# A two-layer decoder with product-key experts: ten row buffers, gelu groups of two rows, a wider spread of the mixer

### What does this kernel compute?

```python
def compress(kv, pe, w1, w2):            # keys and values; w1 is 2048 x 256
    blocks = kv[:, cmp_idx] + pe[None, None, :, None, :]
    flat = jnp.moveaxis(blocks, 3, 2).reshape(B, n_cmp, Hkv, NSA_CMP_BLOCK * dh)
    return jax.nn.gelu(flat @ w1) @ w2
...
def peer_ffn(x, w_q, sub_keys, u, v):    # u and v: 16384 experts x 1024
    ...
    def block(xb):                       # 128 tokens
        q = (xb @ w_q).reshape(PEER_BLOCK, PEER_HEADS, 2, PEER_D_KEY // 2)
        s = jnp.einsum('thpd,pnd->thpn', q, sub_keys)
        ...                              # top 16 experts of 16384, for each of 8 heads
        g = jax.nn.softmax(top_s, axis=-1)
        act = jax.nn.gelu(jnp.einsum('td,thkd->thk', xb, u[expert]))
        return jnp.einsum('thk,thkd->td', g * act, v[expert])
```

### Which lines change?

The row buffers go from 12 to 10. The gelu argument, tanh and weights are made for 2 rows at a time (128 x 2) in place of 4. The sum of a row stands 10 ticks behind its dot product in place of 14. GpSimd issues the gather of v of row m ahead of that of u of row m + 5, and not behind it. Of the value compression weights (2 MB a layer) the first half is loaded once a layer, with those of the keys, and kept for both blocks; the second half goes through the ring as before. In the mixer the gate products go at 2 per 3 ticks (3 per 4 before), the query products of the first head at 4 a tick and the other 112 at 9 per 4 ticks (before: 64 and 64, both at 4 a tick). Key scores come 8 ticks later. In the last step VectorE takes four of the last twelve sums.

```diff
@@ -30,11 +30,11 @@
 N_EXPERTS = N_KEYS * N_KEYS
 UNITS = STEPS * PH
 NDIAG = 4
-GROUP = 4
-ROWS = 12
+GROUP = 2
+ROWS = 10
 DVE_ROWS = (2, 5, 8, 11, 14)
 LEAD = 5
-SUM_AT = 14
+SUM_AT = 10
 GELU_C, GELU_S = 0.044715, 0.7978845608028654
 
 
@@ -95,19 +95,21 @@
 
 WSLOTS = 5
 SLOT_W = 2 * 1040
-L_SMALL, L_CMP, L_OUT, L_Q = 0, 16, 34, 38
-L_GATE = (12, 19, 24, 29)
-L_BR = (18, 23, 28, 33)
-LOADS = 46
+L_SMALL, L_CMP, L_OUT, L_Q = 0, 16, 33, 37
+L_GATE = (12, 18, 23, 28)
+L_BR = (17, 22, 27, 32)
+LOADS = 45
 
 
 TICKS = 256
-KEYS_AT = 16
+KEYS_AT = 24
 HP_FROM = TOPK * PH * (STEPS - 1) + 4
 
 
 def by_vector(n):
-    return n // (TOPK * PH) < STEPS - 1 and n % TOPK in DVE_ROWS
+    if n // (TOPK * PH) < STEPS - 1:
+        return n % TOPK in DVE_ROWS
+    return n >= TOPK * UNITS - 12 and n % 3 == 0
 
 
 SUMS_DVE = [sum(by_vector(m) for m in range(n + 1)) for n in range(TOPK * UNITS)]
@@ -138,7 +140,7 @@
     gate, br = [], []
     t = e + 1
     for i in range(4):
-        gate.append(spread(16, t, 3, 4))
+        gate.append(spread(16, t, 2, 3))
         if i == 0:
             out["cmp"] = max(e + 18, gate[0][-1] + 1)
         ready = (out["cmp"] + 8, out["cmp"] + 28, e + 12 + HP * (SLC0 - 1) + 14, e + 12 + HP * (HEADS - 1) + 12)[i]
@@ -150,7 +152,8 @@
     out["mT"] = t + 1
     out["out"] = spread(16, t + 5, 2, 1)
     out["x"] = out["out"][-1] + 1
-    q = spread(64, out["x"] + 8, 4, 1) + spread(64, 242, 4, 1)
+    q = spread(16, out["x"] + 8, 4, 1)
+    q += spread(112, q[-1] + 1, 9, 4)
     out["q"] = [q[16 * h:16 * h + 16] for h in range(PH)]
     return out
 
@@ -163,9 +166,10 @@
 C1 = C0 + 7
 T_NORM2 = TK["x"] + 2
 FIRST = TK["q"][0][15] + 1 - TICKS
+SECOND = TK["q"][1][15] + 1 - TICKS
 EARLY = 10
 assert TK["out"][-1] < T_NORM2 and T_NORM2 + 5 < TK["q"][0][0] and TK["q"][0][15] < TICKS - 64 + KEYS_AT
-assert TK["q"][3][15] < 242 and TK["q"][7][15] < TICKS + TK["gain1"] - EARLY
+assert TK["q"][7][15] < TICKS + TK["hT0"] - 1 - EARLY
 assert H0 + HP * (HEADS - 1) + 10 <= TK["mT"]
 
 
@@ -209,7 +213,7 @@
         hn = sb("hn", [P, 2, D])
         hT = sb("hT", [P, KC, P])
         rows = sb("rows", [P, ROWS, D])
-        w1k = sb("w1k", [P, 16, CMP_HID])
+        w1k = sb("w1k", [P, 24, CMP_HID])
         diag = sb("diag", [P, NDIAG, P])
         wring = sb("wring", [P, WSLOTS, SLOT_W])
 
@@ -425,8 +429,6 @@
                 eng.wait_ge(ex_full, s + 1)
             elif n in L_BR:
                 eng.wait_ge(pmm_full, JOBS * s + J_GATE + 4 * L_BR.index(n) + 4)
-            elif n == L_CMP:
-                eng.wait_ge(cmp_used, 2 * s + 2)
             elif n < L_GATE[1]:
                 eng.wait_ge(aux_full, AUX[s]["cmp_raw"] + 1)
             else:
@@ -505,16 +507,16 @@
                     chunk(s, L_SMALL + 4, w_in, D)
                     if s % NB == 0:
                         if l:
-                            sp.wait_ge(cmp_used, 2 * NB * l - 1)
-                        sp.dma_start(w1k[:, :, :], nsa_w1_k[l].rearrange("(k p) c -> p k c", p=P)).then_inc(k_landed, 16)
+                            sp.wait_ge(cmp_used, NB * l)
+                        sp.dma_start(w1k[:, 0:16, :], nsa_w1_k[l].rearrange("(k p) c -> p k c", p=P)).then_inc(k_landed, 16)
+                        sp.dma_start(w1k[:, 16:24, :],
+                                     nsa_w1_v[l].rearrange("(k p) c -> p k c", p=P)[:, 0:8, :]).then_inc(k_landed, 16)
                     chunk(s, L_SMALL + 8, w_in, 2 * D, SLOT_W // 2)
                     for i in range(4):
                         chunk(s, L_GATE[i], w_in, SMALL + BRANCH_GATE[i] * D)
                         if i == 0:
-                            for q in range(2):
-                                n = L_CMP + q
-                                load(s, n, slot(LOADS * s + n)[:, 0:2048].rearrange("p (k c) -> p k c", k=8),
-                                     nsa_w1_v[l].rearrange("(k p) c -> p k c", p=P)[:, 8 * q:8 * q + 8, :])
+                            load(s, L_CMP, slot(LOADS * s + L_CMP)[:, 0:2048].rearrange("p (k c) -> p k c", k=8),
+                                 nsa_w1_v[l].rearrange("(k p) c -> p k c", p=P)[:, 8:16, :])
                         v, ks = ((w_br_lru, 2), (w_br_fox, 2), (w_br_dil, 1), (w_br_nsa, 2))[i]
                         load(s, L_BR[i], pair_of(s, L_BR[i])[:, 0:ks, :], v[l].rearrange("(k p) c -> p k c", p=P))
                     if s == 0:
@@ -674,18 +676,19 @@
                             for k in range(16):
                                 if k % 4 == 0:
                                     yield C0 + 4 * t + k // 4
-                                if t == 0:
-                                    if k == 0:
-                                        pe.wait_ge(k_landed, 16 * (l + 1))
-                                    w = w1k[:, 8 * (k // 8):8 * (k // 8) + 8, :]
+                                c = 2 * t + k // 8
+                                if c < 3:
+                                    if c == 0 and k == 0:
+                                        pe.wait_ge(k_landed, 32 * (l + 1))
+                                    w = w1k[:, 8 * c:8 * c + 8, :]
                                 else:
                                     if k % 8 == 0:
-                                        landed(pe, s, L_CMP + k // 8)
-                                    w = slot(LOADS * s + L_CMP + k // 8)[:, 0:2048].rearrange("p (k c) -> p k c", k=8)
+                                        landed(pe, s, L_CMP)
+                                    w = slot(LOADS * s + L_CMP)[:, 0:2048].rearrange("p (k c) -> p k c", k=8)
                                 r = 32 * (k % CG)
                                 last = mmul(paux[r:r + n, t * CMP_HID:(t + 1) * CMP_HID], cin[:, t, k, 0:n], w[:, k % 8, :],
                                             start=(k < CG), stop=(k >= 16 - CG), skip_group_check=True)
-                                if (t, k) in ((0, 15), (1, 7)):
+                                if (t, k) == (1, 7):
                                     last.then_inc(cmp_used, 1)
                         last.then_inc(aux_full, 1)
                         yield C1 + 2
@@ -853,7 +856,9 @@
                         weigh(n)
                     if tick == FIRST:
                         key_scores(0)
-                    if -1 <= g < UNITS - 2 and j == KEYS_AT:
+                    if tick == SECOND:
+                        key_scores(1)
+                    if 0 <= g < UNITS - 2 and j == KEYS_AT:
                         key_scores(g + 2)
                     for lane in lanes:
                         lane.to(tick)
@@ -1121,14 +1126,14 @@
                 lanes = ([Lane(mixer(s), first_tick(s)) for s in range(STEPS)] + [Lane(final(), TICKS * (STEPS - 1))])
                 for tick in range(-TICKS, TICKS * STEPS + 24):
                     g, j = tick // 32, tick % 32
-                    if 0 <= g < UNITS and j % 8 == 1 and j > 8:
-                        gelu_tanh(g, j // 8 - 1)
+                    if 0 <= g < UNITS and j % 4 == 1 and j > 4:
+                        gelu_tanh(g, j // 4 - 1)
                     if 1 <= g <= UNITS and j == 1:
-                        gelu_tanh(g - 1, 3)
+                        gelu_tanh(g - 1, TOPK // GROUP - 1)
                     n = (tick + 1 - SUM_AT) // 2
                     if tick % 2 == 1 and 0 <= n < TOPK * UNITS and not by_vector(n):
                         diagonal(n)
-                    if -1 <= g < UNITS - 1 and j == 5:
+                    if -1 <= g < UNITS - 1 and j == 14:
                         softmax_exp(g + 1)
                     for lane in lanes:
                         lane.to(tick)
@@ -1164,6 +1169,9 @@
 
                 for m in range(-LEAD, TOPK * UNITS):
                     n = m + LEAD
+                    if m >= 0:
+                        pool.wait_ge(dots_done, m + 1)
+                        gather(peer_v, m)
                     if n < TOPK * UNITS:
                         if n % TOPK == 0:
                             g = n // TOPK
@@ -1176,9 +1184,6 @@
                         if n >= ROWS:
                             sums_wait(pool, n - ROWS)
                         gather(peer_u, n)
-                    if m >= 0:
-                        pool.wait_ge(dots_done, m + 1)
-                        gather(peer_v, m)
 
             @block.vector
             def _(dve):
@@ -1589,12 +1594,12 @@
                         close(g // PH - 1)
                     if 0 <= g < UNITS and j % 2 == 0:
                         dot(g, j // 2)
-                    if 0 <= g < UNITS and j % 8 == 7:
-                        gelu_argument(g, j // 8)
-                    if 0 <= g < UNITS and j % 8 == 3 and j > 8:
-                        weights(g, j // 8 - 1)
                     if 1 <= g <= UNITS and j == 3:
-                        weights(g - 1, 3)
+                        weights(g - 1, TOPK // GROUP - 1)
+                    if 0 <= g < UNITS and j % 4 == 3:
+                        if j > 4:
```

(2 more changed lines are left out.)

### What does the profiler show before the change?

One profiled execution on the slowest core, in us unless ns is written; L12 is line 12 of the kernel. 1 busy time (PEld: TensorE's weight loads), 2 busy tenths in 40 slices (PEclk: granted clock), 3 DMA queues, 4 the chain that ended last, 5 costly groups with the idle time before them and its releaser, 6 DMA issues.

```text
span 1945.9 us, 19701 instructions
## 1 busy us (share of the span) xinstructions
PE 1599.4 (82%) x5142; PEld 785.3 (40%) x5142; DVE 1354.0 (70%) x3704; ACT 381.1 (20%) x1192; POOL 1140.7 (59%) x1085
## 2 busy tenths in 40 slices
PE   7998688899896768898887669899978777777776
PEld 3553634454353423444435343345434443222222
DVE  1431477878777776787866777787877687777753
ACT  2321121322120121132212112132212112111111
POOL 2000266565657777555666776656656777777773
PEclk9999889899998989999998889999998998999999
DMA  9667599999999999999999999999999999999996
GB/s 352 226 197 252 219 413 411 407 404 370 413 411 388 410 400 399 410 408 411 381 412 390 407 411 411 387 403 412 400 411 410 389 375 412 409 409 409 409 409 260
DMA packets 211848, 740.25 MB, mean 380 GB/s; under 512 B 21800, under 2 KB 34692, under 8 KB 211736
## 3 DMA queue, kind: packets, MB, share of 16 engines
q0 software_dynamic: 147984, 537.42, 69.8%
q1 hardware_dynamic: 63752, 201.56, 27.0%
HBM read 737.85 MB, written 1.05 MB: 380 GB/s over the span
## 4 chain that ended last, share of the span: by engine, by line
PE 37%; DMA 27%; DVE 18%; issue 10%; POOL 6%; ACT 2%; POOLq 0%; DVEq 0%; SPq 0%; ACTq 0%
DMA rows<-in_peer_u_dram,gidx 24%; PE acc L844 13%; PE pmm L562 12%; POOL rows L1160 6%; DVE rows L1550 6%; PE pmm L822 5%; DVE x L1576 3%; PE pmm L598 1%; PE psc L622 1%; DMA rows<-in_peer_v_dram,gidx 1%; PE paux L550 1%; PE ppo L646 1%; PE ppo L637 1%; DMA wring<-in_peer_w_q_dram 1%; DMA wring<-in_w_in_dram 1%
## 5 line engine op out<-in xcount | busy, mean ns | idle before, releaser
L844 PE MATMUL acc<-rows,diag 128*128 128x512 f32 x1568 | 797.2, 643 | 235.1 <-ACT diag L1115 145.7
L1160 POOL DMA_INDIRECT rows<-in_peer_u_dram,gidx x512 | 555.9, 1086 | 380.6 <-DVE x L1576 184.6
L1160 POOL DMA_INDIRECT rows<-in_peer_v_dram,gidx x512 | 558.9, 1092 | 208.0 <-issue 145.5
L1550 DVE CUSTOM_DVE_ANT_0 rows<-rows,hn 128x1024 f32<-128x1024 f32 x388 | 474.6, 1224 | 179.4 <-DMA rows<-in_peer_u_dram,gidx 172.6
L844 PEld LDWEIGHTS acc<-rows,diag 128*128 128x128 f32 x1568 | 297.1, 203 | 640.8 <-issue 418.9
L562 PE MATMUL pmm<-wring,hT 128*128 128x512 f32 x1024 | 506.1, 615 | 13.2 <-DMA wring<-in_w_in_dram 9.8
L562 PEld LDWEIGHTS pmm<-wring,hT 128*128 128x128 f32 x1024 | 191.6, 199 | 208.0 <-issue 188.9
L1115 ACT ACTIVATE diag<-ident,wv 128x128 f32<-128x128 f32 x392 | 145.8, 392 | 343.6 <-DVE wv L1569 340.7
L1550 DVE CUSTOM_DVE_ANT_0 rows<-rows,pmm 128x1024 f32<-128x1024 f32 x124 | 151.4, 1221 | 84.0 <-DMA rows<-in_peer_u_dram,gidx 82.2
L1576 DVE SCALAR_TENSOR_TENSOR x<-rows,wv,x 128x1024 f32<-128x1024 f32 x120 | 154.3, 1286 | 0.1
L822 PEld LDWEIGHTS pmm<-hT,wring 128*128 128x128 f32 x1024 | 126.1, 199 | 31.3 <-issue 16.9
(11 more groups left out here) (249 smaller groups left out, 1215.9 us busy)
## 6 DMA issues: line engine op xcount, KB each, us to landing
wring<-in_w_in_dram SPq DMA_DIRECT2D x96, 1024.0 KB, 9.5
wring<-in_peer_w_q_dram SPq DMA_DIRECT2D x32, 1024.0 KB, 10.0
wring<-in_w_in_dram SPq DMA_DIRECT2D x16, 1040.0 KB, 9.3
wring<-in_w_out_dram SPq DMA_DIRECT2D x16, 1024.0 KB, 9.1
wring<-in_nsa_w_v_dram SPq DMA_DIRECT2D x8, 1024.0 KB, 30.8
rows<-in_peer_u_dram,gidx POOLq DMA_INDIRECT x512, 10.6
rows<-in_peer_v_dram,gidx POOLq DMA_INDIRECT x512, 10.7
w1k<-in_nsa_w_k_dram SPq DMA_DIRECT2D x2, 2048.0 KB, 22.2
```

The source lines that it names most:

```text
L844: last = mmul(acc[:, half, :], diag[:, m % NDIAG, :], rows[:, n % ROWS, 512 * half:512 * half + 512], start=first, stop=True, skip_group_c ...
L1160: nc.gpsimd.indirect_dma_start(out=rows[:, n % ROWS, :], out_offset=None, in_=table.rearrange("l e d -> (l e) d"), in_offset=bass.Indirect ...
L1550: V.tensor_tensor_reduce(out=rows[:, r, :], in0=rows[:, r, :], in1=h, scale=1.0, scalar=0.0, op0=ALU.mult, op1=ALU.add, accum_out=actv[:, ...
```

### How fast was the old version?

| | before |
|---|---|
| median of 3 runs | 1949.18 us (1947.83 to 1950.43) |
| the profiled execution, its own time | 1947.65 us |
| its span | 1945.9 us |
| granted TensorE clock, mean of the span | 0.938 |
| busy: PE, DVE, POOL, ACT | 1599.4 (82%), 1354.0 (70%), 1140.7 (59%), 381.1 us (20%) |
| moved by DMA | 740.25 MB, mean 380 GB/s |
| queue of the row gathers (software) | 537.42 MB |
| queue of the weight loads (hardware) | 201.56 MB |
| first gather of rows | at about 210 us |

### What did the forecast say?

The prediction took transfers to bound the kernel from about 250 us on; 1949 less 5 (bytes), 8 (dips) and 2 (end), plus 4 (DVE work and fewer buffers), gave 1938 us, 8 times in 10 between 1920 and 1958.

### Did it help?

The kernel now needs 2.6% more time.

| | before | after |
|---|---|---|
| median | 1949.81 us (1947.83 to 1951.24, 4 runs) | 2001.01 us (1999.03 to 2002.76, 4 runs) |
| ratio | | 1.0263, 95% interval 1.0245 to 1.0281 |
| profiled execution, span | 1947.65 us, 1945.9 us | 2000.99 us, 1999.2 us |
| busy: PE, DVE, POOL, ACT | 1599.4, 1354.0, 1140.7, 381.1 us | 1624.0, 1453.2, 1183.8, 391.9 us |
| granted clock | 0.938 | 0.928 |

A forecast was written before the change was run, and what follows sets the result against it.

The forecast's parts named there:

- Its side: Whole kernel: faster by over 0.2% given 0.60, within 0.2% 0.13, slower by over 0.2% 0.27.
- The transfers bound this kernel from 250 us on, and where they are full only bytes and dips count.: From about 250 us on: most slices move 409 to 412 GB/s, so only bytes and dips count there.
- More operations on DVE, priced together with two buffers less at 4 us.: Gelu groups, 256 for 128: 109 us more DVE work, a little showing in mixer stretches; 4 us lost, fewer buffers included.
- The rival named in the prediction: Three attention stretches: DVE binds, 4% longer each, no dip healed, 17 us lost, 1961 us; slower by over 0.2% given 0.27.
- A longer spread of the query products heals dips, 8 us.: Dips after 250 us, some 25 us together: query products at 2.25 a tick give back about a third, 8 us.
- Two buffers and four ticks of lag less.: Row buffers, ten for twelve: less slack for every hiccup, within the 4 us given back with the DVE work.
- 2.1 MB less, 5 us: Value compression weights: one load of 1024 KB less in two of four steps, 5 us at 410 GB/s.
- the end, 2 us: Kernel end: DVE takes four of the last twelve sums from PE, whose last addition waited 10.6 us; about 2 us.

### Why was the prediction wrong?

The forecast was 1938 us, between 1920 and 1958; measured are 2001. Its side was wrong.

The main cause of the slowdown is the gelu group of 2 rows: put alone into the kernel before, it makes 1978 us of 1948, 30 of the 51 us. The second is where the query products were put, together with only ten buffers: with the query ticks alone put back the changed kernel takes 1985 us and not 2001, and with twelve buffers and the query ticks of the change it takes 1985 us as well.

*The transfers bound this kernel from 250 us on, and where they are full only bytes and dips count.* This is the step behind the other misses. Before, the stretches with a mixer ran at 396 to 409 GB/s over 200 us with DVE busy for 73 to 83% of the time and PE up to 94%. That is a schedule in which all keep up only just. DMA moves what GpSimd has issued, GpSimd issues when a dot product or a sum is done, and these stand in the fixed order of DVE and PE among the mixer's work. A full DMA does not show that such an engine has room. (The prediction had DVE busy for 17 to 19 of 20 us in these stretches; that holds for some windows, and over 200 us it is 146 to 166.)

*More operations on DVE, priced together with two buffers less at 4 us.* The busy time was forecast at 109 us and measured at 99 (1354.0 to 1453.2; 5 us of it are the four sums that DVE takes over). The price is the term that was mis-sized: 30 us for the group alone. That it is the added DVE operations and not the handshake with ScalarE, twice as often, is shown by spare operations in the kernel before, on which nothing waits: 110 us more of DVE's busy time cost 25 us (1974 us). Of the other 85 us, 75 went into time in which DVE had waited for u: that wait fell from 255 us to 180. The remaining 5 us between 1974 and 1978 may be the handshake; these two intervals overlap. How the added operations cost the time is shown in part only. DVE's share of the chain of work that ended last grew from 18 to 24% with the spare operations. But GpSimd was busy longer as well, for the same 1024 gathers: 1175.1 us with the spare operations and 1187.3 with the groups of 2 alone, 1140.7 before. And PE was busy 13 us longer in both, at a granted clock of 0.930 and 0.924 in place of 0.938. How much of the 25 to 30 us goes through work of DVE itself that comes late, and how much through slower gathers or the clock, no run parts. The rival named in the prediction (DVE binds, 1961 us) had this mechanism, but gave it 17 us and counted it as the unlikely case.

The Trainium skill, "VectorE: DVE Perf Modes", section on the TRN2 errata, says that such an operation pays a fixed cost per instruction, measured at about 150 cycles at 0.96 GHz, and that many small tiles pay it each. That is 156 ns by estimate; this trace agrees, with 162 ns for 128 x 4 and 162 for 128 x 2. The same section's table has 58 cycles and one per element, 62 ns by estimate for 128 x 2. The section itself calls that row too low for a large copy, and for these small operations the measurement decides against it as well.

*A longer spread of the query products heals dips, 8 us.* It opened larger ones, 20 us for all ticks together. The eight query loads of a step go through five ring slots, and the slots of the first four are free only when the fourth head's last product is done. Of the next four loads one goes into the fifth slot, and three wait for those. Before, these products ended at tick 208 of the step and the next four heads began at tick 242; the three loads of 1 MB, some 10 us each, landed in between. Now the fifth head begins at tick 226, where the fourth ends. PE stands in front of weights that aren't there: 56 us in 12 waits, three a step, against 12.5 us in 3, all of them in the first step, before rows are gathered. Sums of rows stand behind it in PE's order; between 640 and 668 us, in the first such stretch with rows, GpSimd waited 13.2 us in one piece for one of them, and 650 to 670 us moved 309 GB/s. The dip was read as a burst of PE that delays sums. The burst was there, but the gap between the two bursts was what let the ring fill. The time that PE stands is not the price: with twelve buffers PE stands as long (58 us with lag 14, 56 with lag 10). With lag 14 the new ticks cost 10 us there (1994 against 1984 us with the old ones), and with lag 10 the kernel takes 1985 us. The 20 us are the price with ten buffers and lag 10.

*Two buffers and four ticks of lag less.* In the prediction part of the 4 us. (The lag is the ticks between a row's dot product and its sum; the ticks, old or new, are those of gate products, query products and key scores.) With the old ticks the three changes that go together (ten buffers, lag 10, half of the value compression weights kept) cost nothing: 1984 us without them (the kernel before with groups of 2 and v first), 1981 with them, and the intervals overlap. With the new ticks twelve buffers, lag 10 and all weights loaded take 1985 us where ten buffers take 2001. So in these runs the two buffers are worth something (11 to 16 us) only where PE stands in front of the query weights. The lag of 10 is no loss: twelve buffers take 1985 us with it and 1994 us with lag 14.

*v ahead of u.* The prediction had no term for it. With ten buffers it is needed: u first again takes 2023 us. GpSimd's queue is in order, and u of row m + 5 waits for the sum of row m - 5; a v behind it goes out only then. GpSimd's waits for sums rose from 100 to 269 us with it, and its waits for dot products fell from 216 to 86. With twelve buffers the order makes 1978 or 1984 us, which the runs don't part for certain.

*2.1 MB less, 5 us, and the end, 2 us.* The bytes are as forecast (738.18 MB); their 5 us were not measured alone. The end came out somewhat better than said: from the start of the last dot product to the end of the span it is 18.0 us (1981.2 to 1999.2), before 21.7 (1924.2 to 1945.9).

By single steps, in this one order (with twelve buffers and lag 14 the last step is 10 us and not 20): 1948 before; 1978 with groups of 2; 1984 with v first; 1981 with buffers, lag and kept weights; 2001 with the ticks. What is open: the order with twelve buffers, the last 5 us of the group of 2, and by which way the added DVE operations cost their time.

### What carries over to other kernels?

A saturated DMA in the profile doesn't mean that the engines which issue and release its transfers have slack: in a software pipeline with a fixed order, added operations of an engine that is busy for three quarters of the time are not free: here they cost 22 to 30% of their own busy time. Before you smooth bursts of products, look at what the gaps between them are for: when are the slots freed that the next product reads, and how long does their load take. The largest wait in a list is no price, as it can be an old wait under a new name: turning the order of two gathers took 130 us off GpSimd's waits for dot products, put 169 us on its waits for sums, and made the kernel 22 us slower. Add up an engine's waits before you compare. And try two parts of a change together as well as apart: here the new ticks cost 20 us with ten buffers and a lag of 10, and 10 us with twelve and a lag of 14.

### What did the runs show of the hardware?

A VectorE operation on two elements per partition takes about as long as on four: with two tensors as input (f32) 155 to 163 ns in the kernel after, 162 and 163 before. The form with two immediate scalars is less steady: 168 to 428 ns, median 171, mean 274 in the kernel after for 128 x 2; 169 to 404 ns, median 170, mean 179 before for 128 x 4. The long ones go with GpSimd: of the 56 in the kernel after beside which no gather was running none took over 171 ns, and of the 200 beside a running gather 122 took over 200. With the spare operations in the kernel before, both widths stand in one trace: beside a gather 59 of 106 took over 200 ns at 128 x 2 and 10 of 109 at 128 x 4. Why the narrower one suffers more, these runs don't show.

The "DMA" line in tenths and the DMA share hide what matters here: 0.96 to 1.03 of share stood beside 359 to 409 GB/s. The GB/s line showed it.
